# Plain F32 products in four column tiles in the feed-forward part of a two-block transformer kernel

**Trace summary.** The page is one execution under the profiler, slowest core; times in us unless marked ns, Lnnn a source line. Parts: engine busy times, 40 slices in busy tenths (PEclk is TensorE's granted clock), DMA queues, the critical chain, the costliest instruction groups (busy, mean ns, idle before and its releaser), DMA issues.

```text
span 1794.0 us, 38835 instructions
## 1 busy us (share of the span) xinstructions
PE 1706.6 (95%) x17029; PEld 1071.1 (60%) x17029; DVE 701.4 (39%) x1207; ACT 522.5 (29%) x916; POOL 56.2 (3%) x54
## 2 busy tenths in 40 slices
PE   6999999999989999999999999999999999998876
PEld 3776677896668778888876344434535353442313
DVE  3673864335776766666675111011011111110011
ACT  3435844334565655445453000000000000000001
POOL 0120000010200000000000000000000000000000
PEclk9999999999999999999998999999999999999999
DMA  9453035554424745555559999999999999999995
GB/s 340 141 209 120 2 119 204 142 159 95 83 72 162 192 141 188 188 192 189 180 195 396 425 408 399 423 424 425 423 426 423 425 423 425 425 423 426 423 426 226
DMA packets 152399, 498.13 MB, mean 278 GB/s; under 512 B 27624, under 2 KB 54672, under 8 KB 121520
## 3 DMA queue, kind: packets, MB, share of 16 engines
q1 hardware_dynamic: 150272, 491.85, 71.7%
q0 software_dynamic: 912, 3.31, 0.6%
q10 hardware_dynamic: 1056, 0.57, 0.1%
HBM read 494.62 MB, written 1.07 MB: 276 GB/s over the span
## 4 chain that ended last, share of the span: by engine, by line
issue 48%; PE 40%; DVE 6%; ACT 4%; POOL 1%; DMA 0%; ACTq 0%; POOLq 0%; DVEq 0%
PE bank L2124 8%; PE bank L2126 8%; PE bank L2125 8%; PE bank L2622 3%; PE bank L2319 2%; PE bank L2623 2%; DVE w_lo L1329 1%; ACT w_hi L914 1%; PE bank L2368 1%; PE bank L2354 1%; PE bank L2148 1%; PE bank L2182 1%; PE bank L2251 1%; PE bank L2400 1%; PE bank L2469 1%
## 5 line engine op out<-in xcount | busy, mean ns | idle before, releaser
L1329 DVE TENSOR_TENSOR w_lo<-raw,w_hi 128x2048 fp32r<-128x2048 f32 x97 | 221.0, 2289 | 168.3 <-ACT w_hi L914 168.3
L914 ACT ACTIVATE w_hi<-raw 128x2048 fp32r<-128x2048 f32 x98 | 185.8, 1908 | 128.8 <-PE bank L2126 86.1
L1989 DVE TENSOR_TENSOR act_s<-act_s,bank 128x384 f32<-128x384 f32 (+1 forms) x40 | 22.7, 617 | 419.9 <-PE bank L2736 419.9
L2124 PE MATMUL bank<-h_both,w_hi 128*128 128x256 f32 (+1 forms) x480 | 153.2, 319 | 2.9 <-DVE w_lo L1329 2.8
L2736 PE MATMUL bank<-ring_top,xe 128*32 128x512 f32 (+1 forms) x1440 | 144.7, 546 | 5.9 <-DMA ring_top<-in_e_w 5.4
L2125 PE MATMUL bank<-h_both,w_hi 128*128 128x256 f32 (+1 forms) x480 | 150.3, 313 | 0.0
L2126 PE MATMUL bank<-h_both,w_lo 128*128 128x256 f32 (+1 forms) x480 | 150.2, 313 | 0.0
L2736 PE MATMUL bank<-ring_h,xe 128*32 128x512 f32 (+1 forms) x1280 | 125.8, 540 | 4.7 <-DMA ring_h<-in_e_w 4.7
L1277 ACT ACTIVATE act_s<-bank 128x384 f32<-128x384 f32 (+1 forms) x40 | 19.1, 543 | 367.6 <-PE bank L2736 367.6
L2622 PE MATMUL bank<-h_both,w_hi 128*128 128x512 f32 x352 | 123.3, 394 | 1.0 <-DVE w_lo L1329 1.0
L2124 PE MATMUL bank<-w_hi,h_both 128*128 128x512 f32 x288 | 115.1, 400 | 0.4 <-DVE h_both L1456 0.4
(11 more groups left out here) (352 smaller groups left out, 2482.2 us busy)
## 6 DMA issues: line engine op xcount, KB each, us to landing
ring_w<-in_e_w SPq DMA_DIRECT2D x72, 1024.0 KB, 25.4
ring_top<-in_e_w SPq DMA_DIRECT2D x56, 1024.0 KB, 23.9
ring_h<-in_e_w SPq DMA_DIRECT2D x40, 1024.0 KB, 22.9
raw<-in_w SPq DMA_DIRECT2D x33, 1024.0 KB, 5.2
ring_low<-in_e_w SPq DMA_DIRECT2D x32, 1024.0 KB, 21.8
raw<-in_w_qkv SPq DMA_DIRECT2D x24, 1024.0 KB, 5.1
ring_top<-in_e_w SPq DMA_DIRECT2D x32, 768.0 KB, 24.1
ring_h<-in_e_w SPq DMA_DIRECT2D x32, 768.0 KB, 23.0
```

Of the source, the lines that this page charges most:

```text
L914: nc.scalar.activation(w_hi[:, split_slot(m), :], raw_unit(m), ACT.Copy).then_inc(hi_ready, 1)
L1329: nc.vector.tensor_tensor(w_lo[:, split_slot(m), :], raw_unit(m), w_hi[:, split_slot(m), :].bitcast(F32), ALU.subtract).then_inc(lo_ready, 1)
L1989: ins = nc.vector.tensor_tensor(act_s[:, t, 0:width], act_s[:, t, 0:width], bank[3 + t][:, 0:width], ALU.mult)
L2124: nc.tensor.matmul(out_, a_hi, b_hi, start=start, stop=False)
```

**Old kernel.**

- Time, median of 3 runs: 1796.93 us (1795.83 to 1797.2)
- Profiled execution, its span: 1794.0 us
- TensorE matmul busy: 1706.6 us, 95% of the span, 17029 instructions
- VectorE busy: 701.4 us (39%)
- ScalarE busy: 522.5 us (29%)
- HBM read: 494.62 MB, 276 GB/s over the span
- One split on ScalarE (L914), on VectorE (L1329): 1908 ns, 2289 ns
- First and last start of the products of the first and third matrix: 652.1 us, 827.1 us
- First product of the next projection: 842.55 us

**Reference program.**

```python
D_MODEL = 1024; SEQ = 256; D_FF = 2816; N_EXPERTS = 8; TOP_K = 2; D_FF_EXPERT = 3584

def swiglu(h, w1, w3, w2):
    hid = jax.nn.silu(jnp.einsum('bsd,df->bsf', h, w1)) * jnp.einsum('bsd,df->bsf', h, w3)
    return jnp.einsum('bsf,fd->bsd', hid, w2)
...
            h = h + swiglu(hn, w1[j], w3[j], w2[j])
```

**Patch.** In the feed-forward the weights are used as they land, in F32, and nothing is split: not the weights, not the normed tokens (`h_f`, written half by ScalarE, half by VectorE), not the gated hidden values. Each product of a 128-wide stationary side becomes four products of 32 columns each, which write four partition groups of one bank. A group of hidden values now takes one bank and not two, so four groups rotate over banks 0 to 3. A `raw` buffer of the feed-forward is freed when TensorE has used it. The rest of the kernel keeps its split parts.

```diff
-    whole_units = [n for n in range(NS) if n not in {unit_at[f"mod{l}", c, half] for l, blocks in MODS for c in blocks for half in range(2)}]
+    whole_units = [n for n in range(NS) if n not in {unit_at[f"mod{l}", c, half] for l, blocks in MODS for c in blocks for half in range(2)} and n not in ff_at.values()]
...
+        h_f = bias_b[:, 0:CH, :]
...
-        def ff_banks(g):
-
-            first = (g - group_at["ff"]) % 2 * 2
-            return bank[first], bank[first + 1]
-
-        def ff_low(g, i):
-
-            return work[:, (g - group_at["ff"]) % 2, i * TOK:(i + 1) * TOK]
+        def late_done(st, c):
+
+            if st != "n3":
+                return (reached(st, "h_lo", c + 1),)
+            by_act, by_dve = c // 2 + 1, (c + 1) // 2
+            return (reached(st, "h_hi", by_act),) + ((reached(st, "h_lo", by_dve),) if by_dve else ())
...
+            def late_norm_even(st):
+
+                for c in range(0, CH, 2):
+                    act.wait_ge(*reached(st, "transposed", c + 1))
+                    nc.scalar.activation(h_f[:, c, 0:TOK], late_turned(c), ACT.Copy, scale=late_gain(st, c)).then_inc(stage_sem["h_hi"], 1)
...
             linear_qk("qkv0")
             attention_filled("s", evac_v("n2"))
             split(at["o0"] + 4)
-            split(at["ff"] + 2)
-            late_norm("n3", None)
+            late_norm_even("n3")
             row_squares("n3", lambda t: xs[:, t, :], late_x("n3", 1), 0)
-            g0 = group_at["ff"]
-            def copy_low(g):
-
-                act.wait_ge(product, g + 1)
-                if g - g0 >= 2:
-                    act.wait_ge(emptied["dve"], emptied_by(g - 2)[1])
-                for i, b in enumerate(ff_banks(g)):
-                    ins = nc.scalar.activation(ff_low(g, i), b[:, TOK:2 * TOK], ACT.Copy)
-                ins.then_inc(sem("ff_low_copied"), 1)
-
             for j in range(HF):
-                split(ff_at[1, j] + 3)
-                copy_low(g0 + 2 * j)
-                act.wait_ge(sem("ff_rooted"), 2 * j + 1)
+                act.wait_ge(emptied["dve"], emptied_by(group_at["ff"] + 2 * j)[1])
                 nc.scalar.activation(hid_s[:, j % 2, :], hid_s[:, j % 2, :], ACT.Silu).then_inc(sem("ff_silu"), 1)
-                split(ff_at[3, j] + 3)
-                copy_low(g0 + 2 * j + 1)
-                act.wait_ge(sem("ff_hid"), j + 1)
-                if j >= 2:
-                    wait_used(act, ff_at[2, j - 2])
-                nc.scalar.activation(hid_hi[:, j % 2, :], hid_f[:, j % 2, :], ACT.Copy).then_inc(sem("ff_hid_hi"), 1)
-                split(ff_at[1, min(j + 1, HF - 1)] + 2)
             split(at["qkv1"] + 2)
...
+            def late_norm_odd(st):
+
+                for c in range(1, CH, 2):
+                    dve.wait_ge(*reached(st, "transposed", c + 1))
+                    nc.vector.tensor_scalar(h_f[:, c, 0:TOK], late_turned(c), late_gain(st, c), None, ALU.mult)\
+                      .then_inc(stage_sem["h_lo"], 1)
...
-            late_norm("n3")
+            late_norm_odd("n3")
             roots("n3", TT)
             late_diag("n3")
...
-            def ff_sum(dst, g):
-
-                dve.wait_ge(sem("ff_low_copied"), g - g0 + 1)
-                for i, b in enumerate(ff_banks(g)):
-                    ins = nc.vector.tensor_tensor(dst[:, i * TOK:(i + 1) * TOK], b[:, 0:TOK], ff_low(g, i), ALU.add)
+            def rooted(dst, g):
+
+                dve.wait_ge(product, g + 1)
+                ins = nc.vector.tensor_tensor(by_tokens(dst), by_tokens(bank[g % 4][:]), root_twice, ALU.mult)
                 ins.then_inc(emptied["dve"], 1)
                 dve.wait_ge(emptied["dve"], emptied_by(g)[1])
 
             for j in range(HF):
-                split(ff_at[1, j] + 3)
                 if j == 0:
                     keep_root("n3")
-                dve.wait_ge(product, g0 + 2 * j + 1)
                 if j >= 2:
                     dve.wait_ge(sem("ff_hid"), j - 1)
-                ff_sum(hid_s[:, j % 2, :], g0 + 2 * j)
-                nc.vector.tensor_tensor(by_tokens(hid_s[:, j % 2, :]), by_tokens(hid_s[:, j % 2, :]), root_twice, ALU.mult)\
-                  .then_inc(sem("ff_rooted"), 1)
-                split(ff_at[3, j] + 3)
-                dve.wait_ge(product, g0 + 2 * j + 2)
+                rooted(hid_s[:, j % 2, :], g0 + 2 * j)
                 if j >= 2:
-                    dve.wait_ge(sem("ff_hid_hi"), j - 1)
-                    dve.wait_ge(sem("ff_hid_lo"), j - 1)
-                ff_sum(hid_f[:, j % 2, :], g0 + 2 * j + 1)
-                nc.vector.tensor_tensor(by_tokens(hid_f[:, j % 2, :]), by_tokens(hid_f[:, j % 2, :]), root_twice, ALU.mult)\
-                  .then_inc(sem("ff_rooted"), 1)
-                dve.wait_ge(sem("ff_rooted"), 2 * j + 2)
+                    wait_used(dve, ff_at[2, j - 2])
+                rooted(hid_f[:, j % 2, :], g0 + 2 * j + 1)
                 dve.wait_ge(sem("ff_silu"), j + 1)
                 nc.vector.tensor_tensor(hid_f[:, j % 2, :], hid_s[:, j % 2, :], hid_f[:, j % 2, :], ALU.mult).then_inc(sem("ff_hid"), 1)
-                dve.wait_ge(sem("ff_hid"), j + 1)
-                dve.wait_ge(sem("ff_hid_hi"), j + 1)
-                if j >= 2:
-                    wait_used(dve, ff_at[2, j - 2])
-                nc.vector.tensor_tensor(hid_lo[:, j % 2, :], hid_f[:, j % 2, :], hid_hi[:, j % 2, :].bitcast(F32), ALU.subtract)\
-                  .then_inc(sem("ff_hid_lo"), 1)
-                split(ff_at[1, min(j + 1, HF - 1)] + 2)
             split(at["qkv1"] + 2)
...
             def spread_root(st):
 
                 pe.wait_ge(*reached(st, "diag", TT))
-                pe.wait_ge(*reached(st, "h_lo", CH))
+                for done in late_done(st, CH - 1):
+                    pe.wait_ge(*done)
...
             def ff_out(j):
                 m = ff_at[2, j]
-                pe.wait_ge(lo_ready, splits_before(m + 1))
-                pe.wait_ge(sem("ff_hid_lo"), j + 1)
-                hi, lo = unit_view(w_hi, m, 2), unit_view(w_lo, m, 2)
+                pe.wait_ge(*raw_landed(m))
+                pe.wait_ge(sem("ff_hid"), j + 1)
+                w = raw_unit(m).rearrange("p (a n) -> p a n", a=2)
                 for half in range(2):
+                    n = slice(half * 512, (half + 1) * 512)
                     for t in range(TT):
                         for c in range(2):
-                            tok = slice(c * TOK + t * P, c * TOK + (t + 1) * P)
-                            n = slice(half * 512, (half + 1) * 512)
-                            ins = three(bank[4 + 2 * t + half][:], hid_hi[:, j % 2, tok], hid_lo[:, j % 2, tok], hi[:, c, n], lo[:, c, n],
-                                        j == 0 and c == 0, j == HF - 1 and c == 1)
+                            for q in range(4):
+                                tok = slice(c * TOK + t * P + q * TILE, c * TOK + t * P + (q + 1) * TILE)
+                                ins = nc.tensor.matmul(bank[4 + 2 * t + half][q * TILE:(q + 1) * TILE, :], hid_f[:, j % 2, tok], w[:, c, n],
+                                                       start=j == 0 and c == 0, stop=j == HF - 1 and c == 1)
                         if j == HF - 1 and (t, half) != (1, 1):
                             ins.then_inc(sem("ff_out_ready"), 1)
                 ins.then_inc(w_used, 1)
@@ -2609,18 +2587,19 @@
                 for kind in (1, 3):
                     m = ff_at[kind, j]
                     g = g0 + 2 * j + (kind == 3)
-                    pe.wait_ge(lo_ready, splits_before(m + 1))
-                    who, n = emptied_by(g - 2 if j else g0 - 1)
+                    pe.wait_ge(*raw_landed(m))
+                    who, n = emptied_by(g - 4)
                     pe.wait_ge(emptied[who], n)
-                    hi, lo = unit_view(w_hi, m, 8), unit_view(w_lo, m, 8)
-                    for i in range(2):
-                        b = ff_banks(g)[i]
-                        for c in range(CH):
-                            if g == g0 and i == 0:
-                                pe.wait_ge(*reached("n3", "h_lo", c + 1))
-                            f = slice(i * P, (i + 1) * P)
-                            nc.tensor.matmul(b[:], hi[:, c, f], h_both[:, :, c, 0:TOK], start=c == 0, stop=False)
-                            ins = nc.tensor.matmul(b[:, 0:TOK], lo[:, c, f], h_hi[:, c, 0:TOK], start=False, stop=c == CH - 1)
+                    w, b = raw_unit(m).rearrange("p (a n) -> p a n", a=8), bank[g % 4]
+                    for c in range(CH):
+                        if g == g0:
+                            for done in late_done("n3", c):
+                                pe.wait_ge(*done)
+                        for i in range(2):
+                            for q in range(4):
+                                f = slice(i * P + q * TILE, i * P + (q + 1) * TILE)
+                                ins = nc.tensor.matmul(b[q * TILE:(q + 1) * TILE, i * TOK:(i + 1) * TOK], w[:, c, f], h_f[:, c, 0:TOK],
```

(9 more changed lines are left out.)

**Estimate beforehand.** The prediction took TensorE to bound the feed-forward: 1797 us, less 70 us for cheaper products, plus 6 us lost at the exit, gave 1733 us, 8 times in 10 between 1724 and 1749 us.

**Effect.** The edit cost 2.6% of the run time.

| | before | after |
|---|---|---|
| Time, median | 1796.38 us (1794.45 to 1797.2) | 1842.2 us (1841.0 to 1844.72) |
| Ratio, 95% interval | | 1.0256 (1.0241 to 1.027): slower |
| Span of the profiled execution | 1794.0 us | 1838.9 us |
| First product of the feed-forward | 652.17 us | 652.58 us |
| Its last product ends | 838.5 us | 881.05 us |

The change made the kernel 45.8 us slower. The last three lines, read from the timelines of TensorE, place it: entry 0.4 us, feed-forward 186.4 to 228.5 us (+42.1), exit 4.0 to 7.6 us (+3.6), 46.1 us in sum; in the span 44.9 us are left.

What follows compares the result with a forecast made beforehand.

Steps and rivals of the forecast that it cites:

- TensorE bounds the feed-forward, and the splits are hidden behind it: Feed-forward: TensorE computes from 652 to 838 us, hardly idle; splits of 1.9 us (ScalarE) and 2.3 us (VectorE) per unit hidden.
- 1408 products at 0.055 us and 352 at 0.11 us, together 114 us: Feed-forward products after the change: 76 and 38 us in place of 184 us, 70 us less on the path.
- Column tiles let small products run side by side: Feed-forward products in four column tiles cost as in the expert part: 0.055 us over 256 columns, 0.11 us over 512.
- The adverse case named: Feed-forward tiles with streamed weights stationary do not overlap: 1760 loads at 0.11 us, kernel about 1812 us; slower, chance 0.03.
- No waits for weights inside: Feed-forward: a weight buffer turns round in 8.7 us, within the 10.4 us of three units, so no waits.
- The exit: After the feed-forward: next projection's second unit lands 1.8 us after the end; its splits delay residual and norm some 6 us.
- The entry may gain half a microsecond, and everything behind only shifts: Feed-forward start: dropped splits, sums and copies may free half a microsecond; what follows, expert part too, simply shifts.

**Why the prediction was wrong.**

The prediction was 1733 us, faster by 64, and the kernel took 1842.2 us, slower by 45.8. Main cause: a plain F32 product costs TensorE more than the three products of rounded parts that it replaced. A unit of weights takes 6.87 us instead of 5.5 to 5.6 us, for 33 units on the path that sets the end: 42 of the 46 us.

- **TensorE bounds the feed-forward, and the splits are hidden behind it.** Right. 98 us of VectorE work and 82 us of ScalarE work went away and gave nothing.
- **1408 products at 0.055 us and 352 at 0.11 us, together 114 us.** This is the step that failed. The two times are right for one *record* of the trace (measured 0.054 and 0.107 us), and the two counts are right for the *products of the program*. Each plain F32 product is two records: 2816 and 704 stand in the trace after. The right sum is 2816 x 0.054 + 704 x 0.107 = 227 us, and 228.5 was measured. (By the rows that it read, 5.36 us for 96 and 3.62 us for 32 records, the sum would have been 118 us and not 114; beside the factor of two this is small.) The trace of the kernel before already had a loop to count by: two F32 products spread the root of a norm over a bank (line L2202), and they stand there as four records. The old parts are one record each, 352 for 352 products, so the two sides of the comparison were counted in different units.
- **What a column costs.** At full clock (2.4 GHz, granted 1.00) the three rounded products take 0.70 us for 512 columns, 3.28 cycles for each; the plain F32 product takes 6.87 us / 8 = 0.859 us for 512, 4.03 cycles. The ratio is 1.23. The Trainium skill ("FP8 and Floating Point Precision", TensorE Precision Notes) puts true FP32 at 4 passes through the array. The measured 4.03 cycles agree; a rounded product takes 0.233 us here, 1.09 cycles for a column, so one F32 product is worth 3.7 of them, not three.
- **Column tiles let small products run side by side.** They do: four of 32 columns together take what one of 128 takes, 0.43 us over 256 columns. But where the stationary side is 128 wide there was nothing to win: with one tile of 128 the kernel took 1840.9 us, with two of 64 1841.4 us, with four of 32 1842.2 us. With half of the tokens moved in the first two matrices and the same number of products the feed-forward fell by 63 us. So streamed columns set the time, not products or weight loads. The Trainium skill ("TensorEngine Tiling (Array Packing)", When to Use Tiling) names column tiling for a left side of at most 64; these runs, at 128, show neither gain nor loss.
- **The adverse case named: tiles do not overlap and each product costs its weight load, 0.11 us, 1812 us in all.** The side of the outcome was named, its cause was wrong: the weight loads of 0.11 us overlap fully (0.054 us for each record), and taking the tiles away changed nothing.
- **No waits for weights inside.** It held, but not for the reason given: a unit is used for 6.87 us and not 3.45, so HBM traffic fell to 133 to 157 GB/s. With half of the tokens, where a unit of the first two matrices is used for 3.5 us, TensorE did stand for 8.5 us in 7 places, but all of them lie in the middle of a unit, where the program waits for nothing, and each ends 1.26 to 1.45 us after a 16 KB packet of instructions has landed. This points to TensorE's instructions and not to the weights.
- **The exit, from the last feed-forward product to the first of the next projection, loses 6 us.** The mechanism was right, the size not: 3.6 us. The second unit of the next projection still waits for the last but one feed-forward unit, but it lands 1.5 us before the end and not 1.8 us after it, since the last unit covers 6.87 us. With only the last matrix unsplit the exit was the same, 7.3 us instead of 4.0.
- **The entry may gain half a microsecond, and everything behind only shifts.** The entry lost 0.4 us. The rest holds nearly: the next projection starts 46.1 us later, the span ends 44.9 us later.

What stays open: that the 8.5 us of gaps with half of the tokens come from late instructions is read from the trace and was not tested. The kernel with only the last matrix unsplit was 23.1 us slower; its trace places 22.6 of them (last matrix 14.0, split pairs and the changes between the two kinds of products 4.0, exit 3.3, entry 1.3), but not why a change costs some 0.1 us, the other pairs run 0.005 us slower and the entry is late.

**What to carry to other kernels.**

Before a count from the program is multiplied by a duration from the trace, find one loop whose trip count is known and see how many records it left; a plain F32 product leaves two, a rounded or split one leaves one. If TensorE is the bound, replace three rounded products by a plain F32 one only where something else is won by it: here it takes 4.03 cycles a column against 3.28. Work taken off VectorE and ScalarE is worth nothing while TensorE never waits for it, and column tiles did nothing here, where the stationary side fills the array anyway.

**What the runs showed of the hardware.**

- For F32 with 128 rows the time of a unit of products is the same with 128x128, 128x64 and 128x32 weights (6.86 to 6.87 us for 8, 16 or 32 products over 512 columns), although the weight loads take 190, 137 and 110 ns each and there are up to four times as many: they overlap with the products that run meanwhile.
- A record with 128 moved columns in four tiles of 32 still costs in proportion, 0.028 us against 0.054 for 256, so at this size no fixed cost for a product shows yet. But only there, with 2816 records at twice the rate, came idle stretches of 0.8 to 1.7 us in the middle of a unit (8.5 us in 7 places), a whole number of instruction packets apart (one for some 127 product records) and each over 1.26 to 1.45 us after such a packet landed.
- Between F32 products in four column tiles and rounded 128x128 ones, each change cost some 0.1 us on either side (0.21 us to the first F32 product instead of 0.12; 0.33 us for the first rounded one instead of 0.23), read in the kernel with only the last matrix unsplit.
